# Sums of squares in the pool stage two rows behind their own instead of one

### What does this kernel compute?

```python
def rmsnorm(x, g):
    xf = x.astype(jnp.float32)
    y = xf * lax.rsqrt(jnp.mean(xf * xf, axis=-1, keepdims=True) + RMS_EPS)
    return (y * g.astype(jnp.float32)).astype(x.dtype)
...
    # odd layers
    h = rmsnorm(x, g[1])
    mix = pool_mixer(u_ext, pos_ext, l, pool_w[j], pool_scale[j])
    x = x + mix
    x = x + 0.5 * swiglu(rmsnorm(x, g[2]), ffn_w_gate[layer, 1], ffn_w_up[layer, 1], ffn_w_down[layer, 1])
```

### What does the change do?

In the pool stage's loop the pending sums were all issued behind the z of the following row. Now one is kept back: behind `z(si, m)` TensorE issues the sum of row `m - 2`, and the sum of row `m - 1` stays pending. At the end of the stage two sums are pending instead of one; the existing `flush` in the FFN's first hook issues them.

```diff
             for m in range(KC):
                 z(si, m)
-                nxt.flush()
+                nxt.flush(1)
                 squares()
```

### What does the profiler show before the change?

The page is one execution under the profiler, slowest core; times in us unless marked ns, Lnnn a source line. Parts: engine busy times, 40 slices in busy tenths (PEclk is TensorE's granted clock), DMA queues, the critical chain, the costliest instruction groups (busy, mean ns, idle before and its releaser), DMA issues.

```text
span 2414.3 us, 42425 instructions; the slowest of 8 cores (2411.5 to 2414.3 us)
## 1 busy us (share of the span) xinstructions
PE 2324.4 (96%) x15519; PEld 1478.1 (61%) x15536; DVE 899.7 (37%) x1810; ACT 628.2 (26%) x1448; POOL 291.0 (12%) x513
## 2 busy tenths in 40 slices
PE   6999999999999997999999999989999999979998
PEld 3555655666666665666656665556666666656665
DVE  3222587522242226222432238762223322362224
ACT  4111154311121114212231114432111211151111
POOL 1001143000100000001000013400000001030000
PEclk9999999999999998999999999999999999989999
DMA  7538432444444442434564534354443544334442
GB/s 166 82 60 139 62 44 42 72 78 75 75 70 80 72 78 45 97 67 77 106 150 68 91 58 72 55 71 71 70 70 54 97 68 72 54 62 80 68 73 75
DMA packets 68408, 184.96 MB, mean 77 GB/s; under 512 B 9616, under 2 KB 18256, under 8 KB 67920
## 3 DMA queue, kind: packets, MB, share of 16 engines
q0 software_dynamic: 53568, 157.34, 40.5%
q1 hardware_dynamic: 14640, 24.90, 3.5%
HBM read 329.58 MB, written 11.99 MB: 141 GB/s over the span
## 4 chain that ended last, share of the span: by engine, by line
PE 85%; DVE 8%; issue 3%; ACT 2%; DMA 1%; DVEq 0%; ACTq 0%; SPq 0%; POOL 0%; POOLq 0%
PE ps_gupair L311 68%; PE ps_bk L311 17%; DVE sb_hT L708 2%; DVE sb_st L807 1%; DVE sb_rp L775 1%; DMA sb_wring<-wgu 1%; DVE sb_xs L882 1%; DMA sb_xs<-xin 0%; DVE sb_reg L833 0%; DVE sb_xs L716 0%; DVEq L281 0%; DVE sb_ovl L757 0%; DVE sb_xs L682 0%; ACT sb_sqr L533 0%; DVE sb_rp L771 0%
## 5 line engine op out<-in xcount | busy, mean ns | idle before, releaser
L311 PE MATMUL ps_gupair<-sb_hT,sb_wring 128*128 128x384 bf16 (+4 forms) x8688 | 1338.9, 317 | 8.7 <-DVE sb_hT L708 4.8
L311 PEld LDWEIGHTS ps_gupair<-sb_hT,sb_wring 128*128 128x128 bf16 x8688 | 852.6, 98 | 490.3 <-issue 21.8
L675 DVE TENSOR_TENSOR sb_ovl<-sb_rp,ps_gupair 128x384 bf16<-128x384 f32 (+4 forms) x528 | 279.2, 529 | 971.6 <-PE ps_gupair L311 967.2
L526 ACT ACTIVATE sb_rp<-ps_gupair 128x384 f32<-128x384 f32 (+4 forms) x528 | 248.2, 470 | 994.3 <-PE ps_gupair L311 994.0
L311 PE MATMUL ps_bk<-sb_ovl,sb_wring 128*128 128x384 bf16 (+4 forms) x2312 | 374.5, 315 | 2.0 <-DVE sb_xs L876 2.0
L311 PE MATMUL ps_gupair<-sb_ovl,sb_wring 128*128 128x384 bf16 (+4 forms) x2312 | 374.4, 315 | 1.1 <-DVE sb_xs L876 0.5
L311 PEld LDWEIGHTS ps_bk<-sb_ovl,sb_wring 128*128 128x128 bf16 x2312 | 226.1, 98 | 127.5 <-issue 3.2
L311 PEld LDWEIGHTS ps_gupair<-sb_ovl,sb_wring 128*128 128x128 bf16 x2312 | 226.1, 98 | 126.3 <-issue 1.7
L910 POOL DMA_DIRECT2D sb_wring<-wgu x176 | 93.6, 533 | 1208.8 <-PE ps_gupair L311 1068.3
L545 ACT ACTIVATE sb_rp<-sb_xs 128x384 f32<-128x384 f32 (+4 forms) x168 | 84.2, 501 | 430.5 <-DVE sb_xs L682 430.3
L708 DVE SCALAR_TENSOR_TENSOR sb_hT<-sb_xs,sb_cst,ps_bk 128x384 bf16<-128x384 f32 (+4 forms) x280 | 148.7, 584 | 28.7 <-ACT ps_bk L555 28.5
(11 more groups left out here) (122 smaller groups left out, 824.3 us busy)
## 6 DMA issues: line engine op xcount, KB each, us to landing
sb_wring<-wgu POOLq DMA_DIRECT2D x176, 512.0 KB, 5.9
sb_wring<-wd POOLq DMA_DIRECT2D x128, 352.0 KB, 5.4
sb_wring<-wmi POOLq DMA_DIRECT2D x46, 256.0 KB, 5.6
sb_wring<-wmo POOLq DMA_DIRECT2D x16, 256.0 KB, 4.5
sb_xs<-xin SPq DMA_DIRECT2D x4, 768.0 KB, 17.7
y_main<-sb_xs SPq DMA_DIRECT2D x8, 384.0 KB, 2.5
sb_xs<-xin SPq DMA_DIRECT2D x4, 400.0 KB, 7.7
sb_xs<-xin SPq DMA_DIRECT2D x1, 1536.0 KB, 6.3
```

The costliest lines, as they stand in the source:

```text
L311: return self.e.matmul(out, lhsT=lhsT, rhs=rhs, start=start, stop=stop)
L526: self.e.activation(out=M.rp[:, sl.i, 0:n], in_=M.bank[ug.i][:, 0:n], func=AF.Silu).then_inc(S.silu.h, S.silu.tick((g.i, f, j, s.idx)))
L675: self.e.tensor_tensor(out=M.aT[:, j, s.c0:s.c1], in0=M.rp[:, sl.i, 0:n], in1=M.bank[uu.i][:, 0:n], op=ALU.mult).then_inc(S.a.h, S.a.tick( ...
```

### What were the times without the change?

| | |
|---|---|
| time, median of 3 runs | 2416.09 us (2416.08 to 2416.6) |
| the profiled execution | 2415.87 us, span 2414.3 us |
| PE busy | 2324.4 us (96% of the span) |
| DVE busy | 899.7 us (37%) |
| ACT busy | 628.2 us (26%) |
| pool stages | about 929 to 961 us and 2123 to 2157 us |

### What was predicted before the run?

It took TensorE's waits for squares, 11.7 and 12.6 us in the two pool stages, as the most to regain. Terms 1 + 2 + 1 + 2 x 1.3 = 6.6 us, 6 taken: 2410.1 us, range 2405.5 to 2414.0.

### What happened to the run time?

The edit hardly moved the run time (-0.3%).

| | before | after |
|---|---|---|
| time, median of 8 runs | 2416.31 us | 2410.12 us |
| ratio, 95% interval | | 0.997 (0.9959 to 0.9981) |
| span of the slowest core in the profile | 2414.3 us | 2408.4 us |
| first pool stage, mean of 8 cores (lowest to highest) | 31.57 us (31.33 to 31.75) | 27.35 us (26.88 to 27.51) |
| second pool stage, the same | 33.90 us (33.89 to 33.92) | 30.32 us (30.29 to 30.34) |

Three of the eight runs after the change, of 2448 to 2790 us, show a lower granted clock on the cores of one die; the median of 2410.12 us counts them, and the ratio rests on the other five (2408.42 to 2410.26 us, median 2409.08 us).

The account below looks back on a forecast made before the run.

Parts of the forecast that it names:

- Most of the wait does not come back: Both pool stages: waits for squares of 11.7 and 12.6 us are the ceiling; most turns into waits for a free bank.
- About 3 us in the middle of the first stage: First pool stage, inside: about 1 us gained from 944 to 950 and 2 us in the rest.
- The stretch that was named as having room: First stage, 944 to 950: VectorE works 4.83 and TensorE 4.04 of 6.00 us; about 1 us to gain.
- About 1.3 us at each end: End of each group's pool stage: last z starts earlier, held-back sum follows FFN's first tile; FFN entered some 1.3 us earlier.
- 1 us in the middle of the second stage: Second pool stage, inside: about 1 us gained, by the same reading as in the first stage.
- a stretch where nothing can be gained: Second stage, 2136 to 2141: TensorE itself is the limit, busy 4.96 of 5.00 us at a granted clock of 0.50.
- The other side, a half clock that reaches some 10 us further into the FFN: FFN behind the stages: rows bunched differently, lost half is 5 us; with only the ends gained, 2418.5 us.

### Why was the prediction right?

**The main cause.** In the pool stage TensorE alternates the z of a feature row (0 to 7 in each block) with the sum of squares of an earlier row. It works in the program's order, and a sum that waited for VectorE's add and ScalarE's square held up everything behind it: the next z inside the stage, and the FFN at its end. With each sum two rows behind, TensorE's waits for squares fell from 24.3 us (11.7 and 12.6 in the two stages) to 5.0 us, and the stages from 31.57 to 27.35 and from 33.90 to 30.32 us, 7.8 us in all. The gain has two parts. With the order changed only inside the stages they lost 2.7 and 2.1 us; with it changed only at their ends, 1.0 and 1.1 us; the remaining 0.5 and 0.4 us come only when both are done: then the last z starts 0.82 us ahead of the add of row 6, and not 0.07 us behind it. The Trainium skill, page "Perfetto Trace Analysis", section "Tensor Engine Instruction (MATMUL, LD_WEIGHTS)", says that TensorE's execution queue reorders only so far as to pull weight loads ahead of running matmuls. The trace of before agrees: no z of the two stages passed a waiting sum, and a sum that waited 1.37 us was followed by the next z 0.16 us later.

```profile
2133.55 0.32 PE L311 MATMUL ps_bk<-sb_sqr,sb_onesD 128*128 128x384 bf16 x1 [1.37 <-ACT sb_sqr L533]
2133.71 0.39 PE L311 MATMUL ps_gupair<-sb_band,sb_ovl 128*128 128x128 bf16 x6
```

**The size.** The forecast was 2410.1 us, 6 us less; 2410.12 us was measured, against 2416.31 us before, and the ratio of 0.997 stands for 4.6 to 9.9 us. That the two figures agree to 0.02 us is luck. The sum was 6.6 us, cut to 6 without a reason given; the stages gave 7.8 us, one term was too small, and the slowest core passed on less than the stages gave.

**Most of the wait does not come back: right.** The forecast took 24.3 us of wait as a ceiling and expected about a quarter of it, because VectorE alternates adds with rows of h. Of the 19.3 us of waiting that went away, 8.6 us came back as waits for the adds that free z's two banks, 2.9 us as gaps shorter than 0.15 us and as matmul time, and the stages gained 7.8 us. Where VectorE had been busy throughout (4.29 of 4.29 us over four rows of the second stage), the change gave 0.1 us. With each sum three rows behind instead of two the waits for squares disappeared and waits for adds took their place, and the last adds of the two stages came only 0.4 and 0.1 us earlier.

**About 3 us in the middle of the first stage: right.** With the order changed only inside the stages, 2.7 us were measured. The stretch that was named as having room gave the 1 us expected of it: four rows took 4.58 us with VectorE busy 3.87, and 3.67 us with it busy all the time.

**About 1.3 us at each end: right, with a correction.** The forecast had the last z start early and the FFN no longer wait for the sum of row 6. Issuing both pending sums behind the last z in the changed kernel, so that the FFN waits again, cost 1.5 us in each stage. But keeping a sum back only at the end gave 1.0 and 1.1 us: the last z starts early only if the rows ahead of it were already free of the squares.

**1 us in the middle of the second stage: too small.** This is the term that was mis-sized; 2.1 us were measured with the order changed only inside the stages. On the slowest core the first block became 1.15 us shorter (11.84 to 10.69 us from its first add to the first add of the second block), about what the forecast had for the whole. The step that failed was to call the five microseconds in which TensorE was busy 4.96 of 5.00 us at a granted clock of 0.50 a stretch where nothing can be gained: the four rows there went from 6.33 to 5.50 us. The half clock followed on a stretch in which VectorE set the pace and TensorE was busy 4.37 of 8.00 us. Extra matmuls put there, with the order left as it was, kept TensorE busy 5.75 of 8.00 us and raised the clock of the four rows, which had been 0.59 to 0.65 on the eight cores, to 0.71 on three and 1.00 on five; the rows took 5.77 to 5.94 us. The changed order brought 5.50 us at 0.78 and, on one core with the order changed only inside the stages, 5.38 us at 0.70. So about 0.6 of the 2.1 us at most can be put down to the clock; the rest is the wait itself. How the 0.83 us of these four rows divide is not shown more closely. The Trainium skill, page "TensorE: Matmul & The Clock Gate", section "What's actually happening", says that TensorE is throttled by default and that activity releases it; the trace of the extra matmuls agrees, 1.00 in place of 0.93 while they ran.

**The other side, a half clock that reaches some 10 us further into the FFN:** it did not come. The time from the first stage's exit to the second stage was 1161.2 us before and 1160.8 us after, from the second exit to the end 256.7 and 256.8 us, means of eight cores.

**Why the program shows a little less than the stages.** The slowest core decides, and the cores differ by some microseconds for reasons far from the pool stage: in the profile of after one core entered the first stage about 3 us behind the others. The mean span of the eight cores fell by 7.4 us (2413.0 to 2405.6), the slowest by 5.9.

### What carries over to other kernels?

On an engine that runs in program order, put an instruction that needs the answer of two other engines far enough behind its cause that another engine sets the pace: here a second row gave 7.8 us in the two stages and a third 1.2 us more. Look at the exit of the stage as well as at its inside: here the exit alone gave over a quarter of the gain. Price such a change by what else is busy in each stretch, not by the sum of the waits: of 24.3 us of waiting, 7.8 us were worth something. Do not take a low clock in one stretch as given when the change shortens the idle time in front of it.

### What did the runs show that was not expected?

The granted clock of TensorE around a pool stage changed with the order of a few short matmuls. Take twice the shortfall of the granted clock, summed over 2 us slices from 4 us ahead of a stage's first z to 48 us behind that, as the time at half clock. Around the second stage every core spent 20.4 to 20.5 us at half clock before, and the same with the exit changed alone; after the change every core spent 17.0 to 17.1 us. Around the first stage it was 13.6 to 13.7 us on four cores and 17.0 to 17.1 us on the other four before, and 13.6 to 13.7 us on seven cores and 10.2 us on one after. And with the order left as it was, extra matmuls that do no useful work made the four rows behind them faster by up to 0.56 us.
